# First layer: latents, ups and attention in one program, key latents first, norms by sequence

## The chip, the cores and the metric

One core of one Trainium2 chip. The time is the device time of one execution in microseconds. PE is TensorE, ACT is ScalarE, DVE is VectorE, POOL is GpSimd, SP issues most of the transfers. Each engine works its own queue in program order and waits on semaphores.

## What is computed

Two sequences of 512 tokens, each with 16 learned meta tokens ahead, go through two layers. The change lies in the mixer of the first:

```python
z = h @ w_in
c_q, c_kv, k_r, g_b, g_c, u = jnp.split(z, np.cumsum(IN0_SPLITS)[:-1].tolist(), axis=-1)
q = (rms_norm(c_q, q_a_g) @ w_uq).reshape(b, n_total, MLA_HEADS, MLA_QK)
kv = (rms_norm(c_kv, kv_a_g) @ w_ukv).reshape(b, n_total, MLA_HEADS, MLA_NOPE + MLA_V)
...
q = rms_norm(q, q_g)
k = rms_norm(k, k_g)
...
attn = dense_bidir_attention(q[:, :, :, None, :], k, v).reshape(b, n_total, MLA_HEADS * MLA_V)
```

The query latent has 384 columns, the key latent 256 and 64 rotary ones; four heads of 192 (128 and 64 rotary), values of 128. A gated convolution over the other columns of z runs beside it. All of it is float32.

## The kernel before

**Products.** Every float32 operand is kept as a rounded high part and a low part (the rest), and each product is three matmuls. So each weight piece and each intermediate that PE reads is rounded by ACT and then "split": the difference is written by POOL (weights) or DVE (intermediates).

**Tiles.** The tokens are ten tiles of at most 128: four of 128 and one of meta tokens for each sequence (`NT` = 10, `TILES` = 5).

**Gates** (`gates_steps`). Twelve units of 128 columns of `w_in` go through a ring of three in `w_hi`/`w_lo`. POOL multiplies two gates (`cu`), ACT and DVE convolve, POOL multiplies the third gate (`y`), ACT and DVE round and split y. At the end of this queue stand the first four pieces of the latents' weights (`round_piece`, `split_piece`).

**Latents and ups** (`latents_phase`, one block). In order: ten query latents (24 matmuls of 384 columns each), ten key latents (24 of 320), in four banks; then ten query ups, ten key ups. A latent is normed by DVE (`norm_latent`), turned by PE (three or two transposes), rounded by ACT, split by DVE (L954); then the up is 18 matmuls of 384 or 12 of 512 columns in two banks. ACT copies each up and squares each head with a sum, POOL multiplies by the gain (L846), DVE rotates the queries (`rotate_queries`, six operations) or copies the values. The inverse roots (`rsqrt`, a linked chain of 11 small DVE operations on top of one or two that prepare) are taken for all ten tiles at once.

**Attention** (`attention_phase`, a second block, so all engines meet ahead of it). Eight units of one sequence and one head, five tiles of 106 queries each, 40 tiles. POOL stages keys and queries times their inverse norms (`stage_keys`, `stage_queries`, two operations each), PE turns them in two banks, ACT rounds, DVE splits. These items of the first unit (`start_items`) stand ahead of the loop, as does the tails' work: the 16 meta tokens' values are cleared, copied by six transfers, rounded by ACT and split by DVE. In the loop, PE computes the scores of tile n+1 while the probabilities of tile n-2 are turned; DVE takes maximum and reciprocal, ACT the exponential, POOL normalises. The second layer's attention already gets its projections as `first_steps` inside the block, and takes its last inverse root inside the loop.

Of the kernel before, what the change touches and what calls it, by code (L numbers as in the profile page):

```python
# [8 lines left out]
F32 = mybir.dt.float32  # L9
# [82 lines left out]
def program(nc, x_prompt, x_sample, meta_tokens, mix_norm_g, ffn_norm_g, mla_w_in, mla_q_a_g, mla_kv_a_g,  # L92
# [3 lines left out]
    with ctx:  # L96
# [181 lines left out]
        def gates_steps():  # L278
# [94 lines left out]
            def scalar(act, round_piece):  # L373
# [93 lines left out]
            def gpsimd(pool, split_piece):  # L467
# [6 lines left out]
                for n in range(units + 4):  # L474
                    if n >= units:
                        split_piece(pool, n - units)
                    else:
# [183 lines left out]
            steps.drained, steps.stored, steps.spilled = drained, stored, spilled  # L661
# [26 lines left out]
        def latents_phase(gates):  # L688
# [3 lines left out]
            (lat_done, lat_copied, lat_squared, normed, turned, t_rounded, t_split, up_done,  # L692
             up_copied, up_squared, v_copied, scaled) = (sem(f"lat_{x}") for x in (
                "done", "copied", "squared", "normed", "turned", "t_rounded", "t_split",
                "up_done", "up_copied", "up_squared", "v_copied", "scaled"))
            rank, cols, col0 = (Q_RANK, KV_RANK), (Q_RANK, KV_RANK + ROPE), (0, Q_RANK)
            up_cols = (HEADS0 * QK, HEADS0 * (NOPE + VDIM))
            lat = (mid[:, 0:NT * Q_RANK].rearrange("p (i n) -> p i n", i=NT), ckv)
            lat_gain = (gain_rows[:, 0:Q_RANK], gain_rows[:, Q_RANK:Q_RANK + KV_RANK])
            gr = Q_RANK + KV_RANK  # L700
            head_gain = [gain_rows[:, gr + QK * e:gr + QK * e + n].unsqueeze(1).broadcast_to([P, HEADS0, n])
                         for e, n in enumerate((QK, NOPE))]
            rope_gain = gain_rows[:, gr + QK + NOPE:gr + 2 * QK]
            tables = rope[:, 0:TILES * ROPE].rearrange("p (j c f) -> p j c f", j=TILES, c=2)
            lat_ssq, kr_ssq = (stat[:, 48:48 + NT], stat[:, 58:58 + NT]), stat[:, 36:36 + NT]
            rn_lat = (stat[:, 16:16 + NT], stat[:, 26:26 + NT])
            heads_ssq = (rn_q[:, 0:NT * HEADS0], rn_k[:, 0:NT * HEADS0])

            no_use = (mid[:, NT * Q_RANK:NT * Q_RANK + 768], wide[:, NT * 768:NT * 768 + 512])
            rope_tmp = mid[:, NT * Q_RANK + 768:5 * UNIT]  # L710

            t_hi = [s_hi[:, b * Q_RANK:(b + 1) * Q_RANK] for b in range(2)]
            t_lo = [s_lo[:, b * Q_RANK:(b + 1) * Q_RANK] for b in range(2)]


            pieces = ([(0, k, 2 * cols[0]) for k in range(4)] + [(1, k, 2 * cols[1]) for k in range(4)] +
                      [(2, k, up_cols[0]) for k in range(3)] + [(3, k, up_cols[1]) for k in range(2)])
            ready = [sum(q[0] < which for q in pieces) for which in range(5)]


            round_after = {1: 4, 3: 5, 4: 6, NT - 1: 7, NT + 1: 8, NT + 2: 9, NT + 3: 10, NT + 4: 11, NT + 6: 12}
            x_tile = {8: 1, 9: 2, 10: 3, 11: 0, 12: 6}
            small = 2 * cols[1]

            def home(n, part):

                which, k, size = pieces[n]
                w, s = (w_hi, w_lo)[part], (s_hi, s_lo)[part]
                if which == 0:
                    return w[:, k * size:(k + 1) * size]  # L730
                if which == 1:
                    return (w[:, 4 * 2 * cols[0]:4 * 2 * cols[0] + small], s[:, 2 * Q_RANK:2 * Q_RANK + small],
                            s[:, 2 * Q_RANK + small:2 * Q_RANK + 2 * small], w[:, 0:small])[k]
                t0 = token_column(x_tile[n])
                return (x_hi, x_lo)[part][:, 0:size // P, t0:t0 + P]

            def lat_w(e, part, k):
                return home(ready[e] + k // 2, part)[:, (k % 2) * cols[e]:(k % 2 + 1) * cols[e]]

            def up_w(e, part, k, half):  # L740
                n = up_cols[e] // 2 // P
                return home(ready[2 + e] + k, part)[:, half * n:(half + 1) * n, :]

            def staged(n):

                at = stage[:, (n % 3) * UNIT:(n % 3) * UNIT + pieces[n][2]]
                return at if pieces[n][0] < 2 else at.rearrange("p (b m) -> p b m", m=P)

            def load_piece(sp, n):

                sp.wait_ge(split, gates.units + n - 2)
                which, k, size = pieces[n]
                dst = stage[:, (n % 3) * UNIT:(n % 3) * UNIT + size]
                if which < 2:
                    dst = dst.rearrange("p (k m) -> p k m", k=2)
                    src = mla_w_in[0][2 * k * P:2 * (k + 1) * P, col0[which]:col0[which] + cols[which]].rearrange(
# [1642 lines left out]
```

## Time and profile before

| | |
|---|---|
| median of 3 runs | 2453.73 us (2450.19 to 2454.29) |
| the profiled execution | 2453.41 us, span 2451.6 |
| PE busy | 2336.8 us, 95% of the span |
| DVE, ACT, POOL busy | 1282.1, 905.4, 1237.9 us |

The span is what the trace covers, from the first instruction to the last; 1.8 us lie around it. A stretch in which PE's busy time is well under the stretch's length is one in which matmuls wait. `[5.30 <-POOL w_lo L768]` at the end of a row says that the engine sat idle 5.30 us before it and which instruction ended that.

### The profile page before, as it was taken

What the parts mean: (1) busy time and instruction counts of PE and PEld (TensorE: products, weight loads), DVE (VectorE), ACT (ScalarE), POOL (GpSimd) and SP (SyncE); (2) the same over time, 40 slices, a digit from 0 to 9 for tenths busy, and PEclk for the clock granted to TensorE, in tenths of its full rate; (3) what the DMA queues carried; (4) which work ended last, traced back from release to release, by engine and by line L of the source; (5) the groups of instructions that cost most, each with busy time, mean ns of one, the idle gap of its engine ahead of it and who ended that gap; (6) DMA issues with size and microseconds to landing.
All of it is one profiled execution on the core that took longest, in us unless ns stands there. A gap on an engine that the chain in (4) does not pass through costs nothing. (4 is left out here: it accounts for less than half of the span.)

```text
span 2451.6 us, 37776 instructions
## 1 busy us (share of the span) xinstructions
PE 2336.8 (95%) x14683; PEld 2125.4 (87%) x14683; DVE 1282.1 (52%) x2052; ACT 905.4 (37%) x1934; POOL 1237.9 (50%) x997
## 2 busy tenths in 40 slices
PE   7989969899999999999998998989989999999998
PEld 7989858899899999999997887888878888888886
DVE  5220657626744444444448567863764444444444
ACT  5114546535422222222225346763532222222221
POOL 2342348644555555555542345764465555555551
PEclk9999979999999999999998999999999999999999
DMA  5131010332211111111112100013211111111111
GB/s 204 44 103 60 1 39 1 133 95 84 63 51 48 48 48 43 51 48 52 53 40 69 44 2 1 2 35 99 83 55 52 52 52 52 52 52 52 52 52 73
DMA packets 186487, 137.53 MB, mean 56 GB/s; under 512 B 7244, under 2 KB 176216, under 8 KB 186312
## 3 DMA queue, kind: packets, MB, share of 16 engines
q1 hardware_dynamic: 186192, 135.03, 17.8%
q8 instruction: 119, 1.95, 0.3%
q14 instruction: 56, 0.46, 0.1%
q10 hardware_dynamic: 120, 0.09, 0.0%
HBM read 121.95 MB, written 12.85 MB: 55 GB/s over the span
## 5 line engine op out<-in xcount | busy, mean ns | idle before, releaser
L2085 POOL TENSOR_TENSOR w_lo<-stage,w_hi 128x512 fp32r<-128x512 f32 x384 | 517.2, 1351 | 640.6 <-ACT w_hi L1986 638.4
L1986 ACT ACTIVATE w_hi<-stage 128x512 fp32r<-128x512 f32 x384 | 239.3, 628 | 587.1 <-PE PS L170 584.5
L2294 DVE TENSOR_TENSOR hT<-hT,PS 128x528 f32<-128x528 f32 (+1 forms) x384 | 266.8, 695 | 335.8 <-PE PS L170 334.5
L168 PE MATMUL PS<-x_hi,w_lo 128*128 128x264 f32 (+2 forms) x1152 | 374.6, 325 | 13.5 <-POOL w_lo L2085 6.8
L169 PE MATMUL PS<-x_lo,w_hi 128*128 128x264 f32 (+2 forms) x1152 | 372.2, 323 | 0.0
L170 PE MATMUL PS<-x_hi,w_hi 128*128 128x264 f32 (+2 forms) x1152 | 372.0, 323 | 0.0
L168 PE MATMUL PS<-s_hi,w_lo 128*128 128x264 f32 (+1 forms) x1104 | 353.3, 320 | 3.1 <-DVE s_lo L2248 3.1
L170 PE MATMUL PS<-s_hi,w_hi 128*128 128x264 f32 (+1 forms) x1104 | 353.8, 321 | 0.0
L169 PE MATMUL PS<-s_lo,w_hi 128*128 128x264 f32 (+1 forms) x1104 | 352.6, 319 | 0.0
L168 PE MATMUL PS<-b_hi,w_lo 128*128 128x264 f32 (+1 forms) x864 | 278.8, 323 | 4.3 <-POOL w_lo L2085 4.3
L169 PE MATMUL PS<-b_lo,w_hi 128*128 128x264 f32 (+1 forms) x864 | 278.2, 322 | 0.0
L170 PE MATMUL PS<-b_hi,w_hi 128*128 128x264 f32 (+1 forms) x864 | 276.7, 320 | 0.0
L168 PEld LDWEIGHTS PS<-x_hi,w_lo 128*128 128x128 f32 x1152 | 219.4, 190 | 27.1 <-POOL w_lo L2085 7.3
L169 PEld LDWEIGHTS PS<-x_lo,w_hi 128*128 128x128 f32 x1152 | 219.2, 190 | 13.2
L170 PEld LDWEIGHTS PS<-x_hi,w_hi 128*128 128x128 f32 x1152 | 218.9, 190 | 12.7
L168 PEld LDWEIGHTS PS<-s_hi,w_lo 128*128 128x128 f32 x1104 | 207.5, 188 | 18.7 <-issue 3.7
L169 PEld LDWEIGHTS PS<-s_lo,w_hi 128*128 128x128 f32 x1104 | 207.2, 188 | 16.6
L170 PEld LDWEIGHTS PS<-s_hi,w_hi 128*128 128x128 f32 x1104 | 207.7, 188 | 15.9
L168 PEld LDWEIGHTS PS<-b_hi,w_lo 128*128 128x128 f32 x864 | 162.7, 188 | 20.8 <-POOL w_lo L2085 4.9
L170 PEld LDWEIGHTS PS<-b_hi,w_hi 128*128 128x128 f32 x864 | 162.9, 189 | 12.7
L169 PEld LDWEIGHTS PS<-b_lo,w_hi 128*128 128x128 f32 x864 | 162.4, 188 | 12.0
L168 PE MATMUL PS<-x_lo,w_lo 128*128 128x264 f32 (+1 forms) x480 | 154.9, 323 | 8.7 <-POOL w_lo L2085 8.7
(303 smaller groups left out, 4930.8 us busy)
## 6 DMA issues: line engine op xcount, KB each, us to landing
stage<-in_ffn_w SPq DMA_DIRECT2D x280, 256.0 KB, 2.8
stage<-in_even_w_out SPq DMA_DIRECT2D x32, 256.0 KB, 2.7
stage<-in_odd_w_out SPq DMA_DIRECT2D x32, 256.0 KB, 2.7
stage<-in_mla_w_in SPq DMA_DIRECT2D x12, 512.0 KB, 6.8
stage<-in_gqa_w_qkv SPq DMA_DIRECT2D x12, 512.0 KB, 3.7
h_spill<-hT SPq DMA_DIRECT2D x8, 528.0 KB, 5.1
hT<-h_spill SPq DMA_DIRECT2D x8, 528.0 KB, 6.5
conv_hi<-s_hi SPq DMA_DIRECT2D x4, 528.0 KB, 2.7
```

The source lines that it names most:

```text
L168: T.matmul(out, a_lo, b_hi, start=first, stop=False)
L169: T.matmul(out, a_hi, b_lo, start=False, stop=False)
L170: return T.matmul(out, a_hi, b_hi, start=False, stop=last)
L1986: A.activation(ring(w_hi, n), source(n), ACT.Copy).then_inc(rounded, 1)
L2085: G.tensor_tensor(ring(w_lo, n), source(n), ring(w_hi, n).bitcast(F32), ALU.subtract).then_inc(split, 1)
L2294: V.tensor_tensor(o, o, sums(st.slot), ALU.add).then_inc(drained, 1)
```

## The change

The latents, the ups and attention become one block: `latent_steps` hands its five queues to `attention_phase` as `first_steps`.

- The key latents come first, in two banks (6 and 7), then rounds of one query latent and one key up, then the query ups.
- The pieces of the weights come in the order key, query, key ups, query ups. Three of them are rounded and split ahead of the last product of gates.
- ACT takes the squares of a latent or up before it copies it, and waits for them.
- Inverse roots are taken for five tiles (one sequence) at a time: those of the second sequence's keys and queries inside the attention loop, at tiles 4 and 6.
- The tails' work is done after query up 2 (`tails_after`), the first keys' after 6, the first queries' after 8 and 9 (`items_after`); staging for the second unit goes into the loop (tiles 0 and 1). The tails are rounded in two operations, not eight.
- Layer 1 keeps its order; its waits are only moved into functions.

The core of the diff:

```diff
@@ attention's steps ahead of the loop
+            steps.items_after = {6: (0, 2), 8: (2, 4), 9: (4, 5)}
+            steps.clear_after, steps.keys_after, steps.queries_after, steps.tails_after = 0, 5, 6, 2
@@ gates_steps, ACT
-                    act.wait_ge(done, when_done[n - 3] if n - 3 < units else 3 * units)
-                    if n >= units:
-                        round_piece(act, n - units)
-                    else:
+                    if n == units:
+                        round_piece(act, 0)
+                        round_piece(act, 1)
+                    if n <= units + 1:
+                        act.wait_ge(done, when_done[n - 3])
+                    if n < units:
                         round_unit(n)
+                    elif n <= units + 1:
+                        round_piece(act, n - units + 2)
@@ ACT in latent_steps
+                for i in range(NT):
+                    round_t(i)
+                    if i == NT - 1:
+                        round_t(NT)
+                    copy_latent(NT + i)
+                    copy_up(i)
+                    if i in (4, 5, 7):
+                        round_piece(act, number[("uq", (4, 5, 7).index(i))])
+                for i in range(NT):
+                    if i + 1 < NT:
+                        round_t(NT + 1 + i)
+                    copy_up(NT + i)
+                    if i == NT - 2:
+
+                        A.activation(spare_col, mean_col[:, :], ACT.Exp)
+                    then(i)
@@ PE in latent_steps
+                for i in range(NT):
+                    latent(i)
+                for i in range(NT):
+                    turn(i)
+                    if i == NT - 1:
+                        turn(NT)
+                    latent(NT + i)
+                    up(i)
+                for i in range(NT):
+                    if i + 1 < NT:
+                        turn(NT + 1 + i)
+                    up(NT + i)
+                    then(i)
@@ DVE in latent_steps
+                for n in range(2 * NT):
+                    if n + 1 < 2 * NT:
+                        norm_latent(n + 1)
+                    if 1 <= n <= NT:
+                        copy_values(n - 1)
+                    split_t(n)
...
+                    if n == NT + 1:
+                        latent_rsqrt(Q, 1)
+                    if n >= NT + 2:
+                        rotate_queries(dve, link, n - NT - 2)
+                    if n == NT + 6:
+                        heads_rsqrt(dve, link, Q, 0)
+                    if n >= NT:
+                        then(n - NT)
+                rotate_queries(dve, link, NT - 2)
@@ DVE inside the attention loop
+            def vector_at(dve, link, n):
+                if n == 1:
+                    rotate_queries(dve, link, NT - 1)
+                if n == 4:
+                    heads_rsqrt(dve, link, KV, 1)
+                if n == 6:
+                    heads_rsqrt(dve, link, Q, 1)
```

`then` is attention's `begin`: it does the items, clearing, staging or tails that the first two lines name for that number.

**DVE among the query ups.** Before, each query's norm of the latent (L920) and split (L954) is followed by one rotation, and nothing else:

```order
L920 SCALAR_TENSOR_TENSOR tmp<-mid,stat,gain_rows 128x384
L954 TENSOR_TENSOR s_lo<-PS,s_hi 128x384
L678 TENSOR_TENSOR mid<-wide,rope 128x128
L679 TENSOR_TENSOR mid<-wide,rope 128x128
L680 TENSOR_TENSOR mid<-wide,rope 128x128
L681 TENSOR_TENSOR mid<-wide,rope 128x128
L682 TENSOR_TENSOR wide<-mid 128x4x32
L683 TENSOR_TENSOR wide<-mid 128x4x32
```

Now, at tile 2 (norm L985, split L1009, rotation L685 to L690), the tails' two splits (L1885) stand behind the rotation and ahead of the next tile's norm and split:

```order
L689 TENSOR_TENSOR wide<-wide 128x4x32
L690 TENSOR_TENSOR wide<-wide 128x4x32
L957 ISA
L1885 TENSOR_TENSOR w_hi<-tails_87,w_hi 32x896
L1885 TENSOR_TENSOR w_lo<-tails_87,w_lo 32x128
L985 SCALAR_TENSOR_TENSOR tmp<-wide,stat,gain_rows 128x384
L1009 TENSOR_TENSOR x_lo<-PS,x_hi 128x384
```

The splits of the key items and of the query items stand in the same way behind tiles 6 and 8, and at tile 6 a root stands ahead of them.

**POOL at the start of attention.** Before, all staging stood behind the ups and ahead of the first normalising (L1490, L1494):

```order
L846 TENSOR_TENSOR hT<-hT,gain_rows 128x512 x10
L770 UNCONDITIONAL_BRANCH
L1407 UNCONDITIONAL_BRANCH
L1482 MEMSET gain_rows 96x1024
L1426 TENSOR_TENSOR stage<-hT,rn_all 128x5x128
L1428 TENSOR_TENSOR stage<-hT,rn_all 128x5x128
L1454 TENSOR_TENSOR stage<-wide,rn_all 128x5x128
L1456 TENSOR_TENSOR stage<-wide,rn_all 128x5x128
L1468 TENSOR_TENSOR w_lo<-mid,w_hi 128x512
```

Now the first unit's keys (L1579, L1581) and queries (L1603, L1605) are staged among the gains of the query ups (L879), and the second unit's after the first and second normalising (L1636, L1640):

```order
L879 TENSOR_TENSOR wide<-wide,gain_rows 128x768 x5
L1579 TENSOR_TENSOR stage<-hT,rn_all 128x5x128
L1581 TENSOR_TENSOR stage<-hT,rn_all 128x5x128
L879 TENSOR_TENSOR wide<-wide,gain_rows 128x768
L1603 TENSOR_TENSOR stage<-wide,rn_all 128x5x128
L1605 TENSOR_TENSOR stage<-wide,rn_all 128x5x128
L879 TENSOR_TENSOR wide<-wide,gain_rows 128x768 x3
L1636 TENSOR_TENSOR tmp<-tmp,stat 106x512
L1640 TENSOR_TENSOR tmp<-tmp,stat 106x96
L1579 TENSOR_TENSOR stage<-hT,rn_all 128x5x128
L1581 TENSOR_TENSOR stage<-hT,rn_all 128x5x128
L1636 TENSOR_TENSOR gain_rows<-gain_rows,stat 106x512
```

## Rows read from the trace of the kernel before

**Rows 1.** Stretches: length, busy PE, PEld, DVE, ACT, POOL (xinstructions), PEclk, DMA share, GB/s.

```profile
257.00:341.00 84.00, 72.54 (x347) 60.11 (x345) 63.05 (x138) 45.10 (x196) 30.37 (x19) 0.94 0.00 1
...
341.00:368.00 27.00, 12.68 (x69) 11.53 (x69) 12.61 (x37) 9.91 (x33) 15.59 (x15) 0.68 0.25 88
368.00:483.00 115.00, 106.55 (x874) 99.36 (x872) 84.15 (x197) 74.79 (x205) 88.51 (x108) 1.00 0.20 72
```

**Rows 2.** Waits of PE, 257 to 368 us: who waited for whom, total, times, longest.

```profile
PE PS L1620 <- POOL stage L1428: 12.6, 2, 9.9
```

**Rows 3.** Timeline of PE, POOL, ACT at the latents' start (start, duration, instruction, idle before).

```profile
176.43 0.69 PE L168 MATMUL PS<-w_hi,x_lo 128*128 128x384 f32 x1 [5.30 <-POOL w_lo L768]
...
180.90 2.44 POOL L495 TENSOR_TENSOR wide<-wide 128x1056 f32<-128x1056 f32 x1
...
183.38 1.08 ACT L465 ACTIVATE s_hi<-wide 128x1056 fp32r<-128x1056 f32 x1 [7.88 <-POOL wide L495]
184.37 0.57 ACT L792 ACTIVATE mid<-PS,stat 128x384 f32<-128x384 f32 x1
...
189.87 1.56 POOL L768 TENSOR_TENSOR w_lo<-stage,w_hi 128x640 fp32r<-128x640 f32 x1 [6.53 <-ACT w_hi L764]
```

**Rows 4.** Timeline of ACT: latent copies, two of the query's, two of the key's.

```profile
192.19 0.58 ACT L792 ACTIVATE mid<-PS,stat 128x384 f32<-128x384 f32 x1 [2.39 <-PE PS L170]
...
196.35 0.58 ACT L792 ACTIVATE mid<-PS,stat 128x384 f32<-128x384 f32 x1 [3.02 <-PE PS L170]
...
235.65 0.53 ACT L792 ACTIVATE hT<-PS,stat 128x320 f32<-128x320 f32 x1 [1.50 <-PE PS L170]
...
239.16 0.53 ACT L792 ACTIVATE hT<-PS,stat 128x320 f32<-128x320 f32 x1 [1.50 <-PE PS L170]
```

**Rows 5.** Timeline of ACT: copies of query ups (768 columns), of the last key ups (512).

```profile
265.94 0.81 ACT L818 ACTIVATE wide<-PS 128x768 f32<-128x768 f32 x1 [1.07 <-PE PS L170]
...
269.44 0.81 ACT L818 ACTIVATE wide<-PS 128x768 f32<-128x768 f32 x1 [1.06 <-PE PS L170]
...
271.36 0.51 ACT L812 ACTIVATE s_hi<-PS 128x384 fp32r<-128x384 f32 x1
...
338.21 0.60 ACT L822 ACTIVATE hT<-PS 128x512 f32<-128x512 f32 x1 [0.79 <-PE PS L170]
...
341.05 0.60 ACT L822 ACTIVATE hT<-PS 128x512 f32<-128x512 f32 x1 [0.86 <-PE PS L170]
```

**Rows 6.** Timeline of POOL and DVE in one query up: gain, rotation, norm, split.

```profile
277.44 2.01 POOL L846 TENSOR_TENSOR wide<-wide,gain_rows 128x768 f32<-128x768 f32 x1 [1.76 <-ACT wide L818]
...
277.67 1.93 DVE L681 TENSOR_TENSOR mid<-wide,rope 128x128 f32<-128x128 f32 x1
...
280.17 0.62 DVE L920 SCALAR_TENSOR_TENSOR tmp<-mid,stat,gain_rows 128x384 f32<-128x384 f32 x1
280.70 0.55 DVE L954 TENSOR_TENSOR s_lo<-PS,s_hi 128x384 fp32r<-128x384 f32 x1
```

**Rows 7.** Timeline at the start of attention: POOL, the DMA queue SPq, PE.

```profile
348.34 1.26 POOL L1426 TENSOR_TENSOR stage<-hT,rn_all 128x640 f32<-128x640 f32 x1
...
348.40 3.76 SPq L1385 DMA_DIRECT2D gain_rows<-mid  x6
...
350.87 1.97 PE L1620 MATMUL PS<-ident,stage 128*128 128x128 f32 x8 [9.86 <-POOL stage L1428]
...
359.79 0.57 PE L168 MATMUL PS<-x_hi,x_lo 128*106 128x264 f32 x1
...
365.93 1.04 POOL L1490 TENSOR_TENSOR rope<-rope,stat 106x512 f32<-106x512 f32 x1 [4.58 <-DVE stat L1741]
...
367.45 0.53 PE L1650 MATMUL PS<-ident,rope 106*128 106x106 f32 x4
```

**Rows 8.** Timeline of DVE and PE in layer 1's loop, at its last inverse root.

```profile
1493.99 0.50 DVE L1125 TENSOR_SCALAR tmp<-rn_all 128x32 f32<-128x32 f32 x1
...
1497.82 0.66 PE L1620 MATMUL PS<-ident,stage 128*128 128x128 f32 x4 [1.21 <-DVE w_lo L1711]
```

More of the change, by code:

```diff
@@ L686, in program @@
         rn_q, rn_k = rn_all[:, 0:64], rn_all[:, 64:64 + 40]
-        def latents_phase(gates):
-            loaded, rounded, split = gates.loaded, gates.rounded, gates.split
[L692 to L699, printed above, removed]
+        t_kv = [[over(f"t_kv{part}{b}", [P, KV_RANK], F32R, "wide", 2048 + 512 * part + 256 * b) for b in range(2)]
+                for part in range(2)]
@@ new lines, in program, with latent_steps @@
+        up_first = [over(f"up_first{part}", [P, UNIT], F32R, "wide", UNIT * part) for part in range(2)]
+        tails0 = over("tails0", [P, UNIT], F32, "s_hi", TOKENS)
+        def latent_steps(gates):
+            loaded, rounded, split = gates.loaded, gates.rounded, gates.split
+            (lat_done, lat_early, lat_squared, lat_copied, normed, turned, t_rounded, t_split, up_done,
+             up_squared, up_copied, v_copied, scaled, roped, keys_rotated, rn_k_ready, rn_q_ready) = (
+                sem(f"lat_{x}") for x in (
+                    "done", "early", "squared", "copied", "normed", "turned", "t_rounded", "t_split", "up_done",
+                    "up_squared", "up_copied", "v_copied", "scaled", "roped", "keys_rotated", "rn_k_ready", "rn_q_ready"))
+            KV, Q = 0, 1
+            rank, cols, col0 = (KV_RANK, Q_RANK), (KV_RANK + ROPE, Q_RANK), (Q_RANK, 0)
+            up_cols = (HEADS0 * (NOPE + VDIM), HEADS0 * QK)
+            head_size = (NOPE, QK)
+            lat = (ckv, wide[:, NT * Q_RANK:2 * NT * Q_RANK].rearrange("p (i n) -> p i n", i=NT))
+            heads_to = (k_nope, q_tok0)
+            lat_gain = (gain_rows[:, Q_RANK:Q_RANK + KV_RANK], gain_rows[:, 0:Q_RANK])
@@ L718, in latents_phase @@
[L718 to L723, printed above, removed]
-            def home(n, part):
[L727 to L735, printed above, removed]
+            lat_ssq, kr_ssq = (stat[:, 58:58 + NT], stat[:, 48:48 + NT]), stat[:, 36:36 + NT]
@@ new lines, in gpsimd, with scale_heads @@
+            def gpsimd(pool, then):
+                def scale_heads(n):
+                    e, i = divmod(n, NT)
+                    pool.wait_ge(up_copied, n + 1)
+                    o = heads_to[e][:, i, :].rearrange("p (h n) -> p h n", h=HEADS0)
+                    G.tensor_tensor(o, o, head_gain[e], ALU.mult).then_inc(scaled, 1)
+                gates.gpsimd(pool, split_piece)
+                for n in range(4, 10):
+                    split_piece(pool, n)
+                for i in range(NT):
+                    scale_heads(i)
+                    if i in (4, 5, 7):
+                        split_piece(pool, number[("uq", (4, 5, 7).index(i))])
+                for i in range(NT):
+                    scale_heads(NT + i)
+                    then(i)
@@ L1602, in prepare @@
                         use_bank(turn[what])
-                        if first_steps and turn[what] == 0:
-                            pe.wait_ge(first_steps.copied, first_steps.half)
+                        if turn[what] == 0:
+                            first_steps.wait_turns(pe)
                         bank = 4 + turn[what] % 2
@@ L1646, in turn_probs @@
                         p = probs[n % 3]
[L1647 to L1648 removed]
+                        if n == 0:
+                            first_steps.wait_banks(pe)
                         for c in range(MAIN):
@@ L1682, in begin @@
                             prepare(what)
-                    if first_steps:
-                        first_steps.tensor(pe, begin)
-                        pe.wait_ge(first_steps.copied, first_steps.items - 2)
-                    else:
-                        for what in start_items:
-                            prepare(what)
+                    first_steps.tensor(pe, begin)
                     scores(0)
@@ L1779, in _ @@
                             split_bank(("ptail", n - lag, 0))
+                        if n == 2 and not L0:
+                            split_tails()
         class Tail:
```

592 lines of the change are left out of this document (320 added, 272 removed).

## The prediction

> **What bounds the kernel now.** I read the stretches first. In the attention of the first layer (368 to 483 us) PE is busy 106.6 of 115 us at full clock; in the stretch of the ups 72.5 of 84; between them, 341 to 368, 12.7 of 27, at a granted clock of 0.68 [rows 1]. The matmuls are the work that cannot shrink, so the change is worth what it takes out of PE's idle time, less what it adds. The chain that ended last names only the end of the program, so I used the waits: the longest at the start of attention is PE on the staged keys, 12.6 us in two waits [rows 2]. All else is the order of four in-order queues, followed with durations from the rows.
>
> Three markers: the first latent is copied at 184.4 [rows 3]; the last up ends at 341.0 (its copy starts at 341.05) [rows 5]; the first probabilities are turned at 367.5 [rows 7]. From there the loop is the same in both kernels but for two inverse roots.
>
> **The latents' start.** Before, PE had one piece of the latents' weights behind the last gate unit (near 170) and waited 5.3 us for the next; POOL ended the fourth piece's split at 180.9, then y took 2.4 us, its rounding 1.1 [rows 3]. After, three pieces of 640 columns are split before the gates' product, at 1.56 each [rows 3], the first from about 167: to 172.1. The product (2.4, as y in rows 3) ends at 174.5, the centring on ScalarE (1.2, estimate) at 175.7, and only behind that stands the rounding of the fourth piece: 0.7 plus a split of 1.6 gives 178. PE has run three pieces by 173 and waits 5 us again. y still waits for the convolution and the last drains, about 180.7; rounded at 184.3. The latents' copies stand behind that rounding, and now there are only two banks, so the third key latent starts at 186. By then PE has done 7.0 us of latents, before it had done 6.2. Gain 1 us; bounds 4 gained (fourth piece early), 2 lost (the clock, 0.5 here, lasting longer).
>
> **Latents and key ups.** A query latent takes 4.2 us, a key latent 3.5 [rows 4], a key up 2.84 without its turn, a query up 3.5 with it [rows 5]; a key turn 0.25 (estimate: 2 of the 3 transposes). Eight key latents: 186 to 214. Ten rounds of query latent, key turn and key up: 7.28 each, to 286.8, the extra turn 0.3: 287.1. Is that round covered? After an up, ScalarE squares and copies (2.0), rounds the next turned latent (0.4), VectorE copies values (0.7) and splits (0.45): 3.6 against 4.4 of turn and query latent. Yes, with 0.8 spare; the rotation of the keys and the roots lie in the rest. Cost nothing; if the cover fails, up to 1 us a round.
>
> **Query ups.** Ten at 3.5 would end at 322.1. But in program order VectorE does step `then(i)` of attention behind the split of tile i and before the split of tile i+1, while ScalarE's and PE's share of that step waits for up i. So each step opens a hold on PE: up i+1 needs a split that stands behind work that needs up i.
> - Tile 0: the split stands behind the last value copy: 2.0 + 0.7 + 0.5 = 3.2 us.
> - Tile 2, v tails: up 12 ends at 287.1 + 3.2 + 10.5 = 300.8. The tails' buffer is cleared after POOL's gain of tile 10 (up 10 ends at 293.8, plus 2.2 of copying, 1.9 of gain, 2.0 in rows 6 beside VectorE, and 1.0 of clearing, an estimate: 298.9), six transfers issue in 3.8 [rows 7] and land some 1.9 later: 304.6. Round 1.3 and split 1.3 (estimates, from 1.1 for 1056 columns, rows 3), norm 0.5, split 0.5 [rows 6]: 308.2. Hold 7.4; 5.9 if the transfers are early (2.2 + 1.3 + 1.3 + 1.1).
> - Tile 6, key items: behind up 16 ScalarE needs 2.2 (269.44 to 271.36 in rows 5, plus its new wait for the squares), then two roundings and a split, 1.9, PE's transposes under them, the second split, norm, split, 1.7, and some waiting between: 6.4 at least. Ahead of the key splits VectorE has the root of 12 linked steps, while POOL has 1.9 of gain, 2.5 of key staging and 1.9 of gain without a break. VectorE's SBUF product lasts 1.93 us when it meets a POOL operation of 2.01 us [rows 6], so each step that meets one waits it out; then the root ends 6.6 us behind up 16 and the hold is 10. I take 8.5, between them.
> - Tile 8, query items: 2.2 + 1.2 + 0.1 + 0.7 + 0.5 = 4.8 with latencies.
> Sum of holds 23.9. Gaps of that size bring the clock down: 0.94 over the 84 us of the ups [rows 1] is 10 us at 1.2 GHz for two gaps of 3 and 5 us, so I add 1 to 1.5 for each of the last three: 4. The last up ends at 322.1 + 23.9 + 4 = 350, before at 341. Low 344, high 353 (every tile that VectorE shares with POOL at 4.1 instead of 3.5).
>
> The Trainium skill, "SBUF — State Buffer", Who interferes with whom, says that a VectorE operation with two SBUF inputs and a GpSimd operation that reads SBUF exclude each other for the whole instruction, and that issue order decides who blocks. By it tile 6 costs 10, without it 6.4; the row of 1.93 against 2.01 agrees for one pair, and no row shows it for a linked chain under back-to-back POOL work.
>
> **Start of attention.** Before it took 26.4 us (341.05 to 367.45): barrier, staging from 348.3, scores from 359.8 [rows 7]. After: tail items 3.2 behind the last up; scores 1.2 to 2.4 (ten matmuls of 264 columns, scaled from 24 of 384 in 4.2 us, at full and at half clock); maximum, exponential, reciprocal 2.7; first normalising 1.4 (1.04 plus the small one): 9. Then, inside the loop, staging of the second head's keys 2.5 (two of 1.26, rows 7), its two banks turned (1 to 2, eight transposes), rounded and split, 2.3 to 3.4, the second reciprocal and normalising 1.6, values 1.3, queries 2.5, transposes 0.5: 20.5. PE's queue holds the first turned probabilities behind these preparations. Bounds 19.6 and 21.2. The marker comes at 370.5 against 367.5: **3 us later**. The boundary is worth 5.9, and the holds, which the separate phases did not have, eat it with 9.
>
> **In the loop.** Roots of 13 and 12 steps now stand on VectorE at tiles 4 and 6. The nearest row is layer 1's: begun at 1493.99, 3.1 us, PE then idle 1.21 waiting for VectorE [rows 8]. There POOL was idle; here it has some 3 us of queued staging, which the steps wait out. 1.4 to 5 each; I take 3: **6 us**.
>
> **Sum.** +3 + 6 = +9, on 2453.4 us of the profiled execution (span 2451.6, 1.8 around it; the median of the runs is 0.3 above): 2462.5.
>
> **Rivals.**
> - The merge pays (faster). One mechanism: the holds at tiles 2, 6 and 8 are hidden, as layer 1's similar steps are, since there PE's matmuls do not need VectorE's next split. End of ups 287.1 + 35 + 3.2 = 325.3, start 19.6, two roots at 1.4: 344.9 + 2.8 - 367.5 = -20, 2433.6. It decides once holds and dips of tiles 2, 6 and 8 fall from 24.7 to under 11. For it: 26 us at the boundary are really idle. Against: the program order has the waits.
> - No change that can be told: hold at tile 6 at 6.4, tile 2 at 5.9, small dips, roots at 1.4 to 2: end of ups 344.5, marker 364.5, +3: 2450 to 2458.
> - Worse: VectorE, shut out by POOL's gain of 1.3 us in each key round, loses the 0.8 us of spare and PE waits 0.5 a round, and the start of attention stays at 26 since staging has only moved: +5 and up to +5 more, 2468 to 2475.
>
> **How the numbers follow.** This kernel's measurement tells 0.2% (4.9 us) from nothing. The forecast has 0.50, its own range 2458.5 to 2471; no change 0.20; worse 0.08; faster 0.22. So slower 0.58, same 0.20, faster 0.22. The range leaves out most of the faster case and the end of the worst: 2443 to 2473.
>
> **What would show it.** In the trace after: PE waits of 6 to 10 us released by VectorE's latent split (L1009) at the 3rd to 4th, 7th to 8th and 9th to 10th query up, with a granted clock of 0.5 behind them; the last query up near 350; PE waiting for staged keys and queries behind the first two scores; two waits for VectorE near the fifth and seventh score tile. Wrong if the gap before the latents closes, if the holds are under 4 us each, or if the key rounds exceed 7.3 us.

## The result and the profile after

The changed kernel takes **2461.94 us** (median of 8 runs, 2459.39 to 2464.88), the kernel before, run beside it, 2451.93 (8 runs, 2449.75 to 2454.29). The ratio is 1.0041, with a 95% interval of 1.0030 to 1.0052: slower by 10 us, where 2462.5 was forecast. The profiled execution of the changed kernel took 2460.19 us, its span is 2458.41, 6.8 above that of before (2451.59). Those 6.8 us are a balance of larger terms, and the markers of the forecast show them. All rows that follow are from the changed kernel unless the text says otherwise, and they are chosen rows: others stand between them in the trace. Its line numbers differ from those of before, and edits in the experiments shift them again by one or two.

First the latents' start, as a timeline (start, duration, instruction, idle before):

```profile
176.86 0.64 PE L168 MATMUL PS<-w_hi,x_lo 128*128 128x320 f32 x1 [5.08 <-POOL w_lo L795]
179.29 2.47 POOL L502 TENSOR_TENSOR wide<-wide 128x1056 f32<-128x1056 f32 x1 [2.49 <-DVE wide L619]
181.79 1.09 ACT L469 ACTIVATE s_hi<-wide 128x1056 fp32r<-128x1056 f32 x1 [7.17 <-POOL wide L502]
184.24 0.41 PE L168 MATMUL PS<-w_hi,x_lo 128*128 128x320 f32 x1 [1.03 <-ACT hT L815]
```

The 5 us gap stayed, as said. y comes 1.6 us earlier than before [rows 3], and the third key latent starts at 184.24, not 186. From there to 285.2, the end of the last key up, PE has no wait at all.

The query ups. The first block is tile 2 (v tails), the second tile 6 (staged keys), the third tile 8 (staged queries):

```profile
301.63 0.95 ACT L1707 ACTIVATE w_hi<-tails 96x896 fp32r<-96x896 f32 x1 [1.05 <-DMA tails<-mid]
302.81 1.08 DVE L1885 TENSOR_TENSOR w_hi<-tails,w_hi 32x896 fp32r<-32x896 f32 x1 [5.84 <-ACT w_lo L1707]
304.12 0.62 DVE L985 SCALAR_TENSOR_TENSOR tmp<-wide,stat,gain_rows 128x384 f32<-128x384 f32 x1
304.80 0.90 PE L915 MATMUL PS<-ident,tmp 128*128 128x128 f32 x3 [6.46 <-DVE tmp L985]
...
320.33 1.86 POOL L879 TENSOR_TENSOR wide<-wide,gain_rows 128x768 f32<-128x768 f32 x1 [1.28 <-ACT wide L835]
320.56 1.67 DVE L969 TENSOR_SCALAR tmp<-rn_all 128x20 f32<-128x20 f32 x1
322.16 1.26 POOL L1579 TENSOR_TENSOR stage<-hT,rn_all 128x640 f32<-128x640 f32 x1
322.27 1.18 DVE L186 TENSOR_SCALAR stat<-tmp 128x20 int32<-128x20 int32 x1
323.38 1.26 POOL L1581 TENSOR_TENSOR stage<-hT,rn_all 128x640 f32<-128x640 f32 x1
323.49 1.19 DVE L187 TENSOR_SCALAR rn_all<-stat 128x20 int32<-128x20 int32 x1
324.60 1.81 POOL L879 TENSOR_TENSOR wide<-wide,gain_rows 128x768 f32<-128x768 f32 x1
324.71 1.74 DVE L189 TENSOR_TENSOR stat<-rn_all 128x20 f32<-128x20 f32 x1
324.78 1.94 PE L1763 MATMUL PS<-ident,stage 128*128 128x128 f32 x8 [3.24 <-POOL stage L1581]
...
326.90 0.18 DVE L189 TENSOR_TENSOR stat<-rn_all 128x20 f32<-128x20 f32 x1
...
328.19 1.28 DVE L1850 TENSOR_TENSOR x_lo<-PS,x_hi 128x512 fp32r<-128x512 f32 x2
328.35 1.27 POOL L1603 TENSOR_TENSOR stage<-wide,rn_all 128x640 f32<-128x640 f32 x1 [1.94 <-DVEq L971]
330.08 0.90 PE L915 MATMUL PS<-ident,tmp 128*128 128x128 f32 x3 [3.36 <-DVE tmp L985]
...
339.02 1.04 PE L1763 MATMUL PS<-ident,stage 128*128 128x128 f32 x8
342.03 0.69 DVE L1850 TENSOR_TENSOR x_lo<-PS,x_hi 128x512 fp32r<-128x512 f32 x1 [7.05 <-ACT x_hi L1675]
344.09 0.45 PE L168 MATMUL PS<-x_hi,x_lo 128*128 128x384 f32 x1 [4.03 <-DVE x_lo L1009]
```

At tile 2 VectorE sits idle 5.84 us for the tails, and PE 6.46 behind it. At tile 6 read the second column of the DVE rows: four steps of one small root take 1.67, 1.18, 1.19 and 1.74 us, and each begins 0.1 to 0.2 us after a POOL operation and ends with it; once POOL is done, the same operation (L189) takes 0.18. From the end of the up (324.78 less 3.24 = 321.54) to the next turned latent (330.08) PE is held 8.5 us. At tile 8 it is 5.1 (339.02 to 344.09), of which PE itself turns the staged queries for 1.04.

The start of attention, where before the first probabilities were turned at 367.45 [rows 7]:

```profile
352.31 0.53 PE L168 MATMUL PS<-x_hi,x_lo 128*106 128x264 f32 x1 [2.90 <-DVE x_hi L1858]
360.70 1.94 PE L1763 MATMUL PS<-ident,stage 128*128 128x128 f32 x8 [3.69 <-POOL stage L1581]
369.39 1.08 PE L1763 MATMUL PS<-ident,stage 128*128 128x128 f32 x4 [4.54 <-POOL stage L1605]
370.27 0.91 PE L1794 MATMUL PS<-ident,tmp 106*128 106x106 f32 x4
```

From here two more markers are needed: the last tile's turned probabilities (T; 483.53 before, 496.61 after) and the first matmul of the output projection behind its weights (493.86 and 504.71). Where the changed kernel stands against the one before: +2.8 at the first turned probabilities, **+13.1** at the last, +10.9 at the projection, +10.2 when the second layer's attention begins (its wait at 1480.96 before, 1491.16 after), +7.7 at its end (1651.45, 1659.11), +6.8 at the end of the span. So the score loop costs 10.3 us, and 6.3 come back later, at two places. One is the seam between loop and projection, here as two windows, of before and of after (length, busy PE, PEld, DVE, ACT, POOL, granted clock, DMA share, GB/s):

```profile
483.53:493.86 10.33, 6.06 (x29) 5.44 (x29) 2.01 (x5) 3.56 (x8) 1.58 (x3) 0.55 0.00 0
```

```profile
496.61:504.71 8.10, 3.83 (x28) 3.42 (x28) 2.00 (x5) 3.56 (x8) 1.57 (x3) 1.00 0.00 0
```

The same matmuls take 6.06 us at a granted clock of 0.55 and 3.83 at 1.00: 2.2 us, and nothing else differs. (One record of PE is missing in the second.) The other is the second layer's attention, first of before, then of after:

```profile
1485.65 3.29 DVE L1746 TENSOR_TENSOR w_hi<-stage,w_hi 32x128 fp32r<-32x128 f32 x4
1488.97 0.69 DVE L1711 TENSOR_TENSOR s_lo<-PS,s_hi 128x512 fp32r<-128x512 f32 x1
1489.81 1.08 PE L1650 MATMUL PS<-ident,gain_rows 128*128 128x128 f32 x4 [5.63 <-DVE s_lo L1711]
```

```profile
1496.58 0.63 PE L1794 MATMUL PS<-ident,gain_rows 128*128 128x128 f32 x4 [2.18 <-DVE s_lo L1850]
1497.06 1.37 DVE L1885 TENSOR_TENSOR w_hi<-stage,w_hi 32x512 fp32r<-32x512 f32 x1
1500.39 0.90 PE L1794 MATMUL PS<-ident,rope 128*128 128x128 f32 x3 [2.35 <-POOL rope L1636]
```

Before, four splits of v tails, 3.29 us, stood ahead of the splits for which PE waited (5.63 us); the change made one operation of 1.37 of them, behind those splits, and the attention of that layer fell from 170.5 to 168.0 us. In all twelve traces of kernels with the new order it takes 167.9 to 168.0. What I had written on the change ("Layer 1 keeps its order") was wrong: the diff does this at its end.

### The profile page after: what moved, and what is told of

The parts are those of the page before. It is cut to its first block and busy times, and to the rows that moved or that the text cites. A ratio compares the mean times of both kernels' runs of the same rounds, so it can differ in the third digit from the quotient of the medians.

```text
span 2458.4 us, 37809 instructions
## 1 busy us (share of the span) xinstructions
PE 2338.7 (95%) x14683; PEld 2133.0 (87%) x14683; DVE 1287.1 (52%) x2092; ACT 907.2 (37%) x1926; POOL 1237.3 (50%) x997
## 3 DMA queue, kind: packets, MB, share of 16 engines
q1 hardware_dynamic: 186192, 135.03, 17.7%
## 5 line engine op out<-in xcount | busy, mean ns | idle before, releaser
L169 PEld LDWEIGHTS PS<-x_lo,w_hi 128*128 128x128 f32 x1152 | 218.8, 190 | 13.1
```

The lines of the kernel that those rows point to most:

```text
L169: T.matmul(out, a_hi, b_lo, start=False, stop=False)
```

## The experiments

**Theory.** The holds come from VectorE's place in its in-order queue, lengthened where POOL locks its chain of linked steps; what a root costs in the loop is what stands behind it in that queue. **Rivals.** The holds come from late data (transfers, staged keys) or from ScalarE and PE's own work; a root costs its own duration wherever it stands; gains are given back at the seam.

Markers of all traces, in us. S to F: from the first matmul of the first scores (behind its wait) to the first turned probabilities (before, most of the staging stands ahead of S); loop: from there to T; seam: from T to the projection. The ratio is to the kernel before in the same runs.

| kernel | S to F | loop | T | seam | median | ratio (95%) |
|---|---|---|---|---|---|---|
| before | 7.7 | 116.1 | 483.5 | 10.3 | 2450.5 to 2451.9 | |
| changed | 18.0 | 126.3 | 496.6 | 8.1 | 2461.9 | 1.0041 (1.0030 to 1.0052) |
| changed, again | 18.9 | 125.5 | 496.5 | 10.4 | 2465.1 | 1.0060 (1.0047 to 1.0072) |
| VectorE a tile later | 18.8 | 125.1 | 484.0 | 10.6 | 2451.4 | 1.0006 (0.9997 to 1.0015) |
| no roots in the loop (left out) | 18.8 | 117.9 | 489.2 | 8.1 | 2453.8 | 1.0018 (1.0009 to 1.0027) |
| staging before the loop | 12.6 | 125.4 | 492.5 | 10.4 | 2461.1 | 1.0037 (1.0024 to 1.0050) |
| tails at tile 4 | 19.1 | 125.7 | 499.2 | 8.1 | 2462.8 | 1.0049 (1.0036 to 1.0061) |
| keys staged at tile 1 | 19.1 | 125.7 | 496.0 | 8.1 | 2460.7 | 1.0039 (1.0026 to 1.0053) |
| key root at tile 2 | 18.0 | 124.1 | 496.2 | 9.5 | 2460.4 | 1.0040 (1.0027 to 1.0053) |
| layer 1's tails first | 18.0 | 126.4 | 498.2 | 8.1 | 2464.8 | 1.0059 (1.0046 to 1.0072) |
| four edits combined | 12.6 | 123.0 | 483.1 | 8.1 | 2449.1 | 0.9994 (0.9986 to 1.0003) |
| roots in waits | 18.9 | 117.8 | 490.6 | 8.1 | 2454.8 | 1.0018 (1.0010 to 1.0027) |
| VectorE later, roots in waits | 17.7 | 117.8 | 482.7 | 8.1 | 2446.7 | 0.9985 (0.9976 to 0.9994) |
| the same, staging before | 12.6 | 122.0 | 478.5 | 10.5 | 2445.1 | 0.9978 (0.9969 to 0.9987) |

How far the table carries: the changed kernel was measured twice, at 2461.9 and, with other experiments, at 2465.1, 10 and 14 us above the kernel before beside it. Medians between or near these two are not told from it: staging before, tails at tile 4, keys at tile 1, key root at tile 2, layer 1's tails first. For those five the traces alone speak. A trace is one execution, and T carries what differs ahead of the edits: the first key latent is turned between 212.2 and 214.0 us in the thirteen traces of the merged kernel, though nothing differs there in the programs. And the two traces of the one changed kernel divide the same 144.3 or 144.4 us from S to T differently, 18.0 and 126.3 or 18.9 and 125.5, so a loop taken alone is good to 0.9 us.

**VectorE a tile later.**

```diff
-                    if n >= NT:
-                        then(n - NT)
+                    if n > NT:
+                        then(n - NT - 1)
+                then(NT - 1)
                 rotate_queries(dve, link, NT - 2)
```

> One edit: in the stretch of the query ups VectorE does its part of attention's step i one tile later, behind the split of the turned latent of tile i + 1, so that the next up no longer waits for it. PE and ScalarE keep their order. Theory (the holds come from VectorE's place in its own queue): the holds at tiles 6 and 8 shrink from about 8.9 and 4 us to under 2.5 each (PE still waits for POOL's staged keys at tile 6), the one at tile 2 from 6.5 to 2 or 3 (ScalarE's rounding of the v tails still stands ahead of its next rounding), tile 0 stays at 2.7; last up ends near 334 instead of 349, and the whole is 12 to 16 us faster than the changed kernel: 2446 to 2450. Rival (the holds come from ScalarE, POOL and PE's own transposes; VectorE's step only covers them): they stay at 5 or more each, last up at 345 or later, 2457 to 2462. Rival 2 (time is given back at the seam to the output projection, where the clock falls after the loop's end): last up at 334, but the whole only 6 to 8 us faster, 2454 to 2456.

The last up ended near 336.8 (its squares start at 336.91; changed kernel 349.10): 12.2 us earlier, T 12.6 earlier. The waits of PE from 280 to 380 us, grouped (total, times, longest):

```profile
PE PS L1764 <- POOL stage L1582: 8.7, 2, 5.5
PE PS L915 <- DVE tmp L985: 5.5, 3, 3.0
...
PE PS L168 <- DVE x_lo L1009: 2.7, 1, 2.7
```

The hold at tile 8 is gone (the one L1009 wait left is tile 0), the one at tile 2 is 2.96, at tile 6 the waits are still 3.20 for the keys and 2.25 for a norm, not under 2.5 in all: the root stands there ahead of that norm, locked. The theory holds for the ups: VectorE's place makes the larger part of the holds. It promised more than came, 15 us at the last up and 2446 to 2450. The median, 2451.4, is 10.5 below the first measurement of the changed kernel and not told from the kernel before; in this trace the seam took 2.5 us (10.6) of the 12.6.

**No roots in the loop.**

```diff
                 if n == 4:
-                    heads_rsqrt(dve, link, KV, 1)
+                    dve.wait_ge(up_squared, 2 * NT)
+                    V.engine_nop().then_inc(rn_k_ready, 1)
                 if n == 6:
-                    heads_rsqrt(dve, link, Q, 1)
+                    V.engine_nop().then_inc(rn_q_ready, 1)
```

> Leaves out part of the computation: the two inverse roots of the second sequence (its keys' norm at score tile 4, its queries' norm at tile 6); only their semaphores are counted up. So it prices the roots where they stand. Theory: the loop came out 10.3 us longer than before between the first and the last turned probabilities, and two us of that are the second head's query staging at the loop's second tile; the roots are the rest, 8 us, so the last turned probabilities come near 488.5 instead of 496.6. What of it reaches the end depends on the seam, where the profile shows about 4 us given back between the loop and the output projection: 2454 if all of it arrives, 2458 if half is given back. Rival (the forecast's own 3 us each, the other 4 us being staging work of the second head): last turned probabilities near 490.6, 2456 to 2459.

The loop fell by 8.5, from 126.3 to 117.9, as the theory had it (8); against the second trace of the changed kernel, which has the same S to F as this one, by 7.6. The median, 2453.8, is where the theory had it. Of the 10.3 us of the loop, the remaining 1.8 lie at the first turned tiles (5.45 us to the second where before it was 3.78): the second head's values and staging.

**Staging before the loop** (`stage_heads(1)` behind the last step ahead of the loop, and not at its tiles 0 and 1).

> One edit: POOL stages the second head's keys and queries behind its last step ahead of the score loop (as the kernel before did) instead of behind the first two normalisings inside the loop. Theory (PE's waits of 3.7 and 4.5 us for staged keys and queries behind the first two score tiles are real path): staging needs POOL from about 350.5 to 355.6, done before the first normalising is wanted (356.7); the two waits fall to under 1.5 each, the first probabilities are turned at 365 to 366 instead of 370.3, and the whole is 4 to 5 us faster, 2457 to 2458. Rival (the start of attention is set by the chain maximum, exponential, normalising, transposes, which staging only fills): first turned probabilities at 369 or later, 2461 to 2462.

The start took 12.6 us instead of 18.0, and T came 4.1 earlier though the scores began 2.2 later in this trace, so the start is real path. The median moved by 1: three of the five runs took 2461.1 to 2461.7, two 2456.2 and 2457.1 (forecast 2457 to 2458). The profiled one is of the first three, and its seam was 10.4 instead of 8.1. What of the gain arrives, these runs do not settle.

**Tails at tile 4** (`tails_after` 2 made 4).

> One edit: the rounding and splitting of the v tails stand behind tile 4 instead of tile 2 of the query ups, two tiles after their transfers have landed. Theory (the hold comes from the order: ScalarE's copies, rounding, VectorE's split, norm and split, 5.9 us even with the transfers in): the hold of 6.5 us moves to tile 4 and measures 5.4 to 6.2, last up 0 to 1 us earlier, 2461 to 2462. Rival (the late transfers make it): the hold falls under 2.5, last up near 345, 2456 to 2458.

PE's wait moved to tile 4 and measured 5.97 where it had been 6.46: the order makes the hold, the late transfer at most half a us of it. Nothing was won: the last up ended 2.1 us later (its squares start at 351.25), where 0 to 1 earlier was expected. A new wait of 1.19 us stands at tile 2, behind a norm that took 1.98 us beside POOL's gain of 1.88, and behind the wait at tile 4 the granted clock was 0.55 for 6 us.

**Keys staged at tile 1** (`keys_after` 5 made 1).

> One edit on the changed kernel: POOL stages the first head's keys (two operations, 2.5 us) behind its gain of query tile 1 instead of tile 5, so that it is no longer back-to-back busy while VectorE runs the first queries' root of 12 linked steps at tile 6. Theory (the root is locked out by POOL: four of its steps took 1.67, 1.18, 1.19 and 1.74 us instead of some 0.2): root in under 4.5 us instead of 7.6, no wait for the staged keys, the hold at tile 6 falls from 8.9 to 6.4 or less, last up 2 to 4 us earlier; whole 2458 to 2460, unless the clock's place at the seam gives it back. Rival (the hold is the in-order chain alone, the root is beside it): hold at 8.5 to 9, no change.

```profile
320.95 1.88 POOL L879 TENSOR_TENSOR wide<-wide,gain_rows 128x768 f32<-128x768 f32 x1 [1.28 <-ACT wide L835]
321.17 1.69 DVE L969 TENSOR_SCALAR tmp<-rn_all 128x20 f32<-128x20 f32 x1
322.90 0.18 DVE L186 TENSOR_SCALAR stat<-tmp 128x20 int32<-128x20 int32 x1
...
324.48 1.80 POOL L879 TENSOR_TENSOR wide<-wide,gain_rows 128x768 f32<-128x768 f32 x1 [1.65 <-ACT wide L835]
324.60 1.72 DVE L189 TENSOR_TENSOR stat<-rn_all 128x20 f32<-128x20 f32 x1
...
328.68 0.69 PE L915 MATMUL PS<-ident,tmp 128*128 128x128 f32 x2 [5.64 <-DVE tmp L985]
```

With two POOL operations apart in place of four in a row, two steps of the root are locked instead of four; it took 5.6 us instead of 7.6 (not under 4.5), and the hold fell from 8.5 to 6.7 (322.00 to 328.68). The last up came 1.1 us earlier (forecast 2 to 4), the start of attention gave it back, and the median, 2460.7, shows nothing (forecast 2458 to 2460).

**Key root at tile 2.**

```diff
+                    if n == NT + 2:
+                        heads_rsqrt(dve, link, KV, 1)
...
-                if n == 4:
-                    heads_rsqrt(dve, link, KV, 1)
```

> One edit on the changed kernel: the root of the second sequence's key norms (13 linked steps) stands on VectorE at query tile 2, where it waits 5.8 us for the v tails, instead of in the score loop at tile 4. The other root stays in the loop. Theory (leaving both roots out took 8.5 us from the loop, of which 6 at the first one): the loop from the first to the last turned probabilities falls from 126.4 to near 120.5, the hold at tile 2 stays within 1 us of 6.5, the whole is 5 to 6 us faster, 2456 to 2457 (2.3 more or less by the clock's place at the seam). Rival (each root costs about 3 to 4 us by itself, and moving one only makes the next wait longer): loop at 122.5 or more, whole 2458 to 2461. Rival 2 (the root at tile 2 is locked by POOL and makes the hold longer by 2 us or more).

The hold at tile 2 grew by 0.2 only (6.66), so the root there was all but free. But the loop gained 2.3 us, not 6, and the median was 2460.4, not 2456 to 2457: my theory of two separate prices fell, and its first rival, that moving one root only makes the next wait longer, was right. In the loop the other root now stands alone:

```profile
386.30 0.15 DVE L1880 RECIPROCAL stat<-stat 106x1 f32<-106x1 f32 x1
386.98 0.95 DVE L969 TENSOR_SCALAR tmp<-rn_all 128x20 f32<-128x20 f32 x1
...
390.40 0.69 DVE L1850 TENSOR_TENSOR x_lo<-PS,x_hi 128x512 fp32r<-128x512 f32 x1
...
392.02 0.16 DVE L1880 RECIPROCAL stat<-stat 106x1 f32<-106x1 f32 x1
392.26 1.04 POOL L1636 TENSOR_TENSOR tmp<-tmp,stat 106x512 f32<-106x512 f32 x1 [4.06 <-DVE stat L1880]
```

The root takes 3.4 us, the splits behind it 1.6, and the next reciprocal comes 5.7 us after the last; POOL's normalising and PE's transposes hang on it. One root alone costs 6.2 us (124.1 less 117.9), both 8.5; from S to T it is 5.4 and 7.6. The second falls into the slack that the first has opened: that is my reading of the two sums, no run shows it by itself.

**Layer 1's tails first** (in layer 1 alone: four splits again, ahead of the step's others).

> The change also touched the second attention layer: VectorE's split of its v tails is one operation at the end of loop step 2, where before it was four operations (3.3 us) ahead of the splits of that step. This puts the old place and the four operations back, in the second layer alone. Theory (that edit made the second layer's attention 2.5 us shorter, which the forecast had at nothing): PE's wait there is 5 us or more again instead of 2.2 and 2.4, and the whole is 2.5 us slower than the changed kernel, 2464 to 2465. Rival (the second layer's gain comes from elsewhere, for one ScalarE's order or the clock): no change, 2461 to 2463.

```profile
1497.71 3.30 DVE L1887 TENSOR_TENSOR w_hi<-stage,w_hi 32x128 fp32r<-32x128 f32 x4
1501.04 0.69 DVE L1850 TENSOR_TENSOR s_lo<-PS,s_hi 128x512 fp32r<-128x512 f32 x1
...
1501.88 1.09 PE L1794 MATMUL PS<-ident,gain_rows 128*128 128x128 f32 x4 [5.63 <-DVE s_lo L1850]
```

The wait of 5.63 us is back, and the layer's attention takes 170.6 (before 170.5, changed 168.0). So the cause of these 2.5 us is shown, by the trace. The median, 2464.8, was forecast at 2464 to 2465, but it lies between the two measurements of the changed kernel and proves nothing.

**Four edits combined.**

> Four edits together on the changed kernel: VectorE's part of each attention step a tile later, the first keys staged at tile 1, the key root of the second sequence in the wait for the v tails, and the second head staged ahead of the score loop. Theory (waits add up where they stand at different places): 10 to 12 us from the first edit, 2 to 3 from the second, 5 to 6 from the third, 4 to 5 from the fourth less 2 at the seam: 18 to 24 us under the changed kernel, 2438 to 2444, and 8 to 14 under the kernel before. Rival (the pieces share one slack, VectorE in the stretch of the query ups, so that the root moved there and the later steps collide): 2446 to 2451, no better than the kernel before.

T came 13.5 us earlier and the median to 2449.1 instead of 2438 to 2444, not told from the kernel before: the rival (2446 to 2451) was right. PE's wait at the v tails grew to 9.09 us. The keys' staging at tile 1 and the gain behind it, three POOL operations in a row, locked the rotation (steps of 1.34, 1.35 and 1.89 us), and the root and the tails' split came only behind it.

**Roots in waits** (keys' root at query tile 8, queries' root at score step 2).

> Nothing is left out: both roots of the second sequence are still made, each at a place where the trace of the changed kernel has VectorE waiting. The keys' root goes to query tile 8 (VectorE waits 7.05 us there for the staged queries' items), the queries' root to score step 2 (VectorE waits 5.55 us there for ScalarE). Theory (what a root costs is what stands in its engine's queue behind it, 8.5 us for the two in the loop against 2.5 us of work each): the keys' root becomes free, the queries' root meets 3.6 us of POOL work at its start and ends some 1 us late; the loop falls from 126.4 to 118 to 120, the whole 6 to 8 us faster, 2454 to 2456, 2.3 less or more by the seam. Rival (as with the keys' root moved to tile 2 alone, where 6 us were expected and 2.3 came: the loss only moves to the next root or the next wait): loop at 122 or more, whole 2458 to 2462.

```profile
337.22 0.17 DVE L967 TENSOR_TENSOR rn_all<-rn_all,stat 128x20 f32<-128x20 f32 x1
...
339.77 1.81 DVE L191 SCALAR_TENSOR_TENSOR rn_all<-stat,rn_all 128x20 f32<-128x20 f32 x1
343.76 0.69 DVE L1850 TENSOR_TENSOR x_lo<-PS,x_hi 128x512 fp32r<-128x512 f32 x1 [2.18 <-ACT x_hi L1675]
```

VectorE still waits 2.18 us behind the first root: it is free. From the squares of one up to those of the next it is 9.79 us there (340.95 to 350.74), without the root 9.88. The second root has four steps held (0.61 to 1.19 us) and takes 6.0 us at score step 2, and yet the loop is 117.8, as with no roots at all. The median is 7.2 below the first measurement of the changed kernel and 10.3 below the second, which stood beside it. Nothing is left out here, so the price of a root is its place.

**VectorE later, roots in waits.**

> The two edits together: VectorE's part of attention's steps a tile later, and both roots at the places of waits. Theory: the gain of the first (last turned probabilities 12.6 us earlier) and of the roots (6 to 8) add, less 1 to 2 for the keys' root, since VectorE's wait at tile 8 is down to some 1 us once its steps come later: last turned probabilities at 477 to 479, whole 2441 to 2445, clearly under the kernel before. Rival (VectorE in the query ups has no room left: 3 us of its 3.5 a tile are taken): the root there costs what it saved, 2448 to 2451, equal to the kernel before.

The loop kept its 117.8, but the start of the scores came 5.1 us earlier than in the changed kernel (347.20 to 352.31), not 12, and 7.1 later than with the first edit alone. Of these 7.1, 1.0 is there already at the first turned key latent. Up to the staged keys of tile 6 3.4 are added: from 308 to 312 us the granted clock was 0.50 here and 1.00 there. The last 2.7 come behind it, where the root at tile 8, with one step locked for 1.74, brings back a wait of 1.36 ahead of the last up. T came at 482.7 (forecast 477 to 479), and the median, 2446.7, is above the 2441 to 2445 of the theory and under the 2448 to 2451 of the rival. It is 4 us under the kernel before.

**Changed, again.**

> The changed kernel as it is, once more, beside the two above: its runs so far lie in two groups, 2459 to 2461 and 2463 to 2465. If the clock's place at the seam makes them, its profile shows the seam (last turned probabilities to the first matmul behind the next wait) at either 8.1 or 10.4 us, and the median stays at 2460 to 2464, 1.0035 to 1.005 of the kernel before.

Same kernel, another seam:

```profile
496.51:506.88 10.37, 6.11 (x28) 5.48 (x28) 2.00 (x5) 3.56 (x8) 1.56 (x3) 0.54 0.00 0
```

T is within 0.1 of the first trace. The span was 5.7 longer, all of it behind T: 2.3 at the seam, 1.4 up to the second layer's attention, 2.0 behind that, where one wait near 1810 took 4.43 us against 2.87. The seam was foreseen, the median not: 2465.1 and a ratio of 1.0060 lie above the forecast (2460 to 2464, 1.0035 to 1.005), and the seam's 2.3 us alone do not make that.

**The same, staging before** (queries' root at step 7).

> Nothing is left out. On top of the later steps of VectorE and the keys' root at query tile 8, the second head is staged ahead of the score loop, and, since VectorE's wait at score step 2 is gone with that, the queries' root goes to step 7, where the trace of the earlier combination has VectorE waiting 2.2 us for ScalarE ahead of the first output's split. Theory: the start of attention (first wait before the scores to the first turned probabilities) takes 12.6 us as in both runs with early staging, instead of 17.7; the root at step 7 (2.5 us of work, one step of it locked for some 1 us) costs 1 to 2 where at step 6 it cost 5.5; the loop takes 119 to 120 instead of 117.8; last turned probabilities near 479, the whole 3 to 4 us under the best so far, 2442 to 2444. Rival (a root ahead of the next reciprocal costs its full chain at any step of the running loop): loop at 122 or more, 2446 to 2449, no gain over the best so far.

S to F took 12.6 as expected, but the loop 122.0: the root costs 4.1 at step 7 too, as the rival had it (taken against 117.8, since no run has the early staging without a root). T is the earliest of all, 478.5; the profiled execution had a seam of 10.5. The median is 2445.1, above the 2442 to 2444 of the theory and 0.22% under the kernel before (0.9969 to 0.9987). This version beats both kernels; from the one above it is not told (5.5 and 4.1 us under the kernel before, intervals that overlap).

## Why the prediction was right

- **The latents' start**: right in kind (the gap of 5 us stayed); the third key latent came 1.8 us earlier than said, 1.4 of it because y was rounded earlier (by 182.88 for 184.3).
- **Latents and key ups**: right. They ended at 285.2 instead of 287.1, the same 1.8 us early as they began; PE has no wait in them (27.2 of the 27.2 us from 258 to 285.2), so the rounds cost nothing.
- **Query ups and holds**: 2.7, 6.5, 8.5 and 5.1 measured against 3.2, 7.4, 8.5 and 4.8; sum 22.8 against 23.9. Ten ups of 3.5 from 285.2 and these make 343.0; the last up ended near 349.0, so the lower clock and the rest cost 6, not 4. The marker was 350: an earlier start (1.9) and smaller holds (1.1) stand against 2 more of the clock and the rest. The first experiment shows that VectorE's order makes most of the holds: 12 us went with it.
- **The rule on the shared port.** At tile 6 four of the root's twelve steps lasted until the POOL operation beside them had ended, two after the keys were moved. The Trainium skill, "SBUF — State Buffer", Who interferes with whom, says that the engine that comes second waits out the other's whole instruction; the trace agrees. Its rule that an operation with one SBUF input does not contend (outside the two-port modes) agrees too: two splits from PSUM took 1.28 us together (0.64 each) beside POOL's staging of 1.27 at 328.35. The first of the two began before that staging, the second lay wholly inside it. The root ended 6.6 us behind the up (328.15 less 321.54), exactly as reckoned from the lock. Only 1.9 us of splits and norm stood between its end and the turned latent, so the hold was 8.5; the 10 was too high by the forecast's own terms, which put some 2.4 behind the root.
- **The start of attention**: +2.8 against +3, from a last up 1.0 earlier than forecast and a start that took 21.3 us instead of 20.5.
- **In the loop**: the step that was mis-sized. "Two roots, 3 us each" measured 8.5 (7.6 from S to T), and 1.8 for the second head's staging was not counted: 10.3 for 6. The error was to price a root by its duration and a wait in a layer whose queue had room; here the next reciprocal stands behind it.
- **Behind the loop** nothing was forecast, and 6.3 us came back in the profiled pair: 2.5 by the tails' split in the second layer, shown, 2.2 by the clock at the seam, 1.5 in small steps, among them a wait near 1800 us of 4.43 in the trace of before and 2.87 in this one, which differs in the two traces of the changed kernel too. The seam is not the change's: over the 14 traces it is 8.1 us in eight, 10.3 to 10.6 in five, 9.5 in one, and one and the same kernel shows both. So the total was met within 0.6 us partly by luck, by terms that cancel: 4.3 too little in the loop, 2.5 too little credited to the second layer. The profiled pair differs by 6.8 and the medians by 10; over both sets of runs the changed kernel stands 10 to 14 us above the one before.
- **The rivals**: "the merge pays" needed holds and clock dips under 11; they came to 26 (20.1 and 6). What it promised at the boundary was there to be had: with VectorE's order and the roots' places mended the merged program is the faster one.

What stays open: what decides at which level the clock is at the seam, how much of an earlier T reaches the median when it is the lower one, and why the changed kernel's second measurement lies 3 us above its first.

## What to carry to other kernels

When phases with in-order queues are merged, ask at each step what stands behind it on the engine that carries the chain: a step placed one tile later was worth 12 us up to the end of the loop, a chain of 2.5 us of small operations cost 5 to 6 at one place and nothing at another. Put small linked chains into waits that the trace shows, and not beside GpSimd's back-to-back work. Read a diff to its end: an edit in shared code that was meant to carry a function over was worth 2.5 us in another layer. And where one program's medians differ by 3 us from one set of runs to the next, read an edit worth less from the trace, from a marker ahead of it to a marker behind it.

## What the runs showed of the hardware

A chain of linked VectorE operations on SBUF moves on by one step for each POOL operation while POOL works without a break: twelve steps of 0.18 us took 7.6 us beside four POOL operations, and 5.6 beside two. With POOL idle a step follows the last by 0.21 us: in the run with both roots in waits twelve steps went by in 2.55 us (337.22 to 339.77), and the thirteenth met a POOL operation and took 1.81. It is not only operations with two inputs: TENSOR_SCALAR on 128x20, one SBUF input, was held 1.67, 1.18 and 1.19 us as well (in which of VectorE's modes it ran, no row shows). And the same instructions of the same program met a granted clock of 1.00 or of 0.54 behind the loop, with 3.83 or 6.11 us of matmuls.
